# Reordering the hand-over from sparse attention to a recurrent stage, with the decay's sigmoid by Ln and Exp for the first two heads

### What is the reference?

```python
w_log = -softplus(-(w0 + tanh(pwd) @ w2)) - 0.5
decay = exp(-exp(w_log))
a = sigmoid(a0 + pad_ @ a2)
kk = pk * k_k;  kk = kk / maximum(sqrt(sum(kk * kk)), 1e-12)
k = pk * (1.0 + (a - 1.0) * k_a)
# per head and token:
#   state = state * decay + (state @ -kk) (kk * a)^T + v k^T;  y = state @ r
bonus = sum(r * k * r_k) * v

score = where(causal, sum_heads(wi * relu(qi @ ki)), -inf)
_, sel = top_k(score, 128)
logits = q_abs @ lat[sel] + rel_bias[...]
p = softmax(logits);  o = (p @ lat[sel]) @ w_uv
```

### What was edited?

For the first two heads ScalarE computes the decay's sigmoid as Exp(-Ln(1 + e)), in place of VectorE's addition and reciprocals. The floor under the root is taken ahead of the scan. GpSimd makes am ahead of k, and km and rt ahead of the after-sum. The table of Ln and Exp is loaded at the end of the sparse stage. In the sparse stage both copies of the turned probabilities come ahead of both exponentials, Tanh moves from the end to the first step, the search is spread over more steps, one more slot of projection steps follows the last transposition, and VectorE mixes the last unit.

```diff
@@ sparse_attention
-        rest, slots = NU * KT - sum(issue), 2 * STEPS + 1
+        rest, slots = NU * KT - sum(issue), 2 * STEPS + 2
@@ its TensorE
-                if t < STEPS:
-                    steps(part_at(t, 1))
+                steps(part_at(t, 1))
@@ its ScalarE
-                for h in range(2):
-                    if t:
-                        keep_pt(t - 1, h)
-                    if t < STEPS:
-                        exps(t, h)
+                if t == 0:
+                    act.wait_ge(s_mix, 1)
+                    wd = T.rw[0:HD, TILE0["wdad"], :]
+                    nc.scalar.activation(wd, wd, ACT.Tanh)
+                if t:
+                    keep_pt(t - 1, 0)
+                    keep_pt(t - 1, 1)
                 if t < STEPS:
                     for h in range(2):
+                        exps(t, h)
+                    for h in range(2):
                         divide(t, h)
-                    for u in done_at[part_at(t, 1)]:
-                        take(u)
-            act.wait_ge(s_mix, 1)
-            wd = T.rw[0:HD, TILE0["wdad"], :]
-            nc.scalar.activation(wd, wd, ACT.Tanh)
+                for u in done_at[part_at(t, 1)]:
+                    take(u)
+            nc.scalar.preload_act_table_set(LN_EXP_SET)
@@ its GpSimd: the split of the weights for unit 4 comes after unit 4's mix,
@@ and the three small operations on the vectors move to the last step
@@ its VectorE
+            search = {t: (2, 2) for t in range(HP)}
+            search.update({t: (1, 2 if t % 5 == 4 else 1) for t in range(HP, 3 * HP - 1)})
...
-                if t < 2 * HP:
-                    top_rounds(2)
+                early, late = search.get(t, (0, 0))
+                top_rounds(early)
                 if t < STEPS:
                     for h in range(2):
                         invert(t, h)
-                if t < 2 * HP:
-                    top_rounds(2)
+                top_rounds(late)
+            u = NU - 1
+            dve.wait_ge(s_pt_k, u + 1)
+            nc.vector.tensor_tensor(T.tile(plan[u][1]), now[:, (u - 4) % 2, :], before[:, (u - 4) % 2, :], ALU.add)
@@ recurrent
         POOL = ["sq", "ka", "k", "l_after", "am", "km", "bhm", "khm", "rt", "bonus"]
+        POOL0 = ["sq", "ka", "am", "k", "km", "rt", "l_after", "bhm", "khm", "bonus"]
+        SCAL0 = ["kq", "e_w", "ln_w", "sig_w", "e_a", "ln_a", "sig_a", "ln_s", "inv_s", "e_before", "e_neg", "dwc", "e_l",
+                 "e_after", "r_weighted"]
+        VECT0 = ["floor", "scan", "l_before", "kk", "b", "bm", "bonus"]
@@ its GpSimd
                 if name == "rt":
+                    pool.wait_ge(s_es, scaled(p, "e_l"))
@@ its ScalarE
-            nc.scalar.preload_act_table_set(LN_EXP_SET)
...
                     e(t[0][:, :], ps_e[:, :], ACT.Exp, scale=-1.0, bias=vec[:, W0, p:p + 1])
+                    if p == 0:
+                        act.wait_ge(s_es, scaled(0, "e_w"))
+                        e(t[0][:, :], t[0][:, :], ACT.Ln, bias=T.ones[:, 0:1])
+                        act.wait_ge(s_es, scaled(0, "ln_w"))
+                        e(t[0][:, :], t[0][:, :], ACT.Exp, scale=-1.0)
@@ its VectorE
-                    dve.wait_ge(s_ev, veced(p, "sig_w"))
-                    dve.wait_ge(s_piece, (SIG - 1) * (p + 1))
+                    if p:
+                        dve.wait_ge(s_ev, veced(p, "sig_w"))
+                        dve.wait_ge(s_piece, (SIG - 1) * p)
+                    else:
+                        dve.wait_ge(s_es, scaled(p, "sig_w"))
...
-            for x in ("sigma0", "sigma1", "sigma2", "root", "sigma3", "scan", "kk", "b", "bm"):
+            for x in ("root", "scan", "kk", "b", "bm"):
                 prepare(0, x)
```

More of the change, by code:

```diff
@@ L2315, in after @@
                 for u in done_at[pos]:
-                    if u + RING < NU:
+                    if u != 4 and u + RING < NU:
                         split_low(u + RING)
@@ L2322, in after @@
                                                 ALU.add).then_inc(s_mix, 1)
+                    if u == 4:
+                        split_low(u + RING)
             def mask(t, h):
@@ L2349, in _ @@
                     after(part_at(t, 1))
[L2350 to L2355, removed]
+                if t == STEPS - 1:
+                    pool.wait_ge(T.s_rvec, 16 * 9)
+                    g, vec = nc.gpsimd, T.rvec
+                    g.tensor_scalar(vec[:, OMKA, :], vec[:, KA, :], -1.0, 1.0, ALU.mult, ALU.add)
+                    g.tensor_scalar(vec[:, W0, :], vec[:, W0, :], -1.0, None, ALU.mult)
+                    g.tensor_scalar(vec[:, A0, :], vec[:, A0, :], -1.0, None, ALU.mult)
         @block.vector
@@ L2511, in recurrent @@
         POOL = ["sq", "ka", "k", "l_after", "am", "km", "bhm", "khm", "rt", "bonus"]
-        pooled = lambda p, name: len(POOL) * p + POOL.index(name) + 1
+        POOL0 = ["sq", "ka", "am", "k", "km", "rt", "l_after", "bhm", "khm", "bonus"]
+        pooled = lambda p, name: len(POOL) * p + (POOL if p else POOL0).index(name) + 1
         SCAL = ["kq", "e_w", "e_a", "ln_a", "sig_a", "ln_s", "inv_s", "e_before", "e_neg", "dwc", "e_l", "e_after",
                 "r_weighted"]
-        scaled = lambda p, name: len(SCAL) * p + SCAL.index(name) + 1
+        SCAL0 = ["kq", "e_w", "ln_w", "sig_w", "e_a", "ln_a", "sig_a", "ln_s", "inv_s", "e_before", "e_neg", "dwc", "e_l",
+                 "e_after", "r_weighted"]
+        scaled = lambda p, name: (len(SCAL0) + len(SCAL) * (p - 1) + SCAL.index(name) if p else SCAL0.index(name)) + 1
         VECT = ["one_w", "floor", "sig_w", "scan", "l_before", "kk", "b", "bm", "bonus"]
-        veced = lambda p, name: len(VECT) * p + VECT.index(name) + 1
+        VECT0 = ["floor", "scan", "l_before", "kk", "b", "bm", "bonus"]
+        veced = lambda p, name: (len(VECT0) + len(VECT) * (p - 1) + VECT.index(name) if p else VECT0.index(name)) + 1
         PROD = ["w", "a", "ss", "bonus"]
@@ L2822, in _ @@
             g.memset(geps[:, 0:1], GN_EPS).then_inc(s_geps, 1)
-            for name in POOL:
+            for name in POOL0:
                 prepare(0, name)
```

### Where does the old version spend its time?

How to read it: one execution, slowest core, us unless ns; L and a number is a source line. 1 busy time by engine, 2 the same in 40 slices (tenths; PEclk the granted TensorE clock), 3 DMA queues, 4 the chain that set the end, 5 groups by cost and what they waited for, 6 DMA issues and landing times. The chain is left out here.

```text
span 1618.6 us, 29747 instructions
## 1 busy us (share of the span) xinstructions
PE 1520.7 (94%) x11588; PEld 1218.7 (75%) x11588; DVE 804.2 (50%) x1936; ACT 772.5 (48%) x1557; POOL 782.5 (48%) x477
## 2 busy tenths in 40 slices
PE   5999999999999999899999998998968998899997
PEld 4888787878888788667777775676757886678876
DVE  4145455454545456344454323398247753354545
ACT  4654637364553643366665633346654432442322
POOL 4734436262534543466545443236657651475551
PEclk8999999999999999899999999999979999999999
DMA  6333132231413221454444115232010001333331
GB/s 140 110 88 108 53 95 85 76 108 53 121 40 108 64 84 53 89 161 145 137 139 123 53 53 157 52 73 59 8 29 3 4 17 28 79 105 97 97 93 53
DMA packets 239124, 130.98 MB, mean 81 GB/s; under 512 B 28646, under 2 KB 233518, under 8 KB 238968
## 3 DMA queue, kind: packets, MB, share of 16 engines
q1 hardware_dynamic: 231448, 114.09, 25.5%
q10 hardware_dynamic: 7536, 14.98, 3.2%
HBM read 126.62 MB, written 2.43 MB: 80 GB/s over the span
## 5 line engine op out<-in xcount | busy, mean ns | idle before, releaser
L1596 POOL TENSOR_TENSOR w_low<-a_w_raw,w_high 128x1024 fp32r<-128x1024 f32 x70 | 173.2, 2476 | 56.3 <-ACT w_high L1483 56.3
L314 PE MATMUL a_proj<-h_low,w_high 128*128 128x512 f32 x488 | 195.9, 402 | 1.2 <-POOL h_low L1614 1.2
L316 PE MATMUL a_proj<-h_high,w_high 128*128 128x512 f32 x488 | 192.1, 394 | 0.0
L315 PE MATMUL a_proj<-h_high,w_low 128*128 128x512 f32 x488 | 191.3, 392 | 0.0
L1609 POOL TENSOR_TENSOR a_sq_low<-a_sq,a_sq_high 128x512 fp32r<-128x512 f32 x48 | 62.9, 1310 | 249.8 <-ACT a_sq_high L1507 249.8
L895 POOL TENSOR_TENSOR w_low<-b_w_raw,w_high 128x1024 fp32r<-128x1024 f32 x40 | 100.4, 2511 | 97.2 <-ACT w_high L729 97.2
L314 PE MATMUL b_proj<-h_low,w_high 128*128 128x512 f32 x288 | 116.4, 404 | 1.4 <-POOL h_low L934 0.8
L316 PE MATMUL b_proj<-h_high,w_high 128*128 128x512 f32 x288 | 113.1, 393 | 0.0
L315 PE MATMUL b_proj<-h_high,w_low 128*128 128x512 f32 x288 | 113.1, 393 | 0.0
L314 PEld LDWEIGHTS a_proj<-h_low,w_high 128*128 128x128 f32 x488 | 91.7, 188 | 24.0 <-issue 1.4
L316 PEld LDWEIGHTS a_proj<-h_high,w_high 128*128 128x128 f32 x488 | 91.7, 188 | 20.3
(11 more groups left out here) (534 smaller groups left out, 4148.1 us busy)
## 6 DMA issues: line engine op xcount, KB each, us to landing
a_w_raw<-in_a_w_in_dram SPq DMA_DIRECT2D x78, 512.0 KB, 3.8
b_w_raw<-in_b_w_in_dram SPq DMA_DIRECT2D x30, 512.0 KB, 4.1
b_ada_w<-in_ada_w_dram ACTq DMA_DIRECT2D x24, 512.0 KB, 3.7
f_wt<-in_w_in_dram SPq DMA_DIRECT2D x19, 512.0 KB, 3.8
sparse_w_raw<-in_w_in_dram SPq DMA_DIRECT2D x17, 512.0 KB, 3.9
a_bias<-scr_a SPq DMA_DIRECT2D x32, 128.0 KB
a_w_raw<-in_a_w_out_dram SPq DMA_DIRECT2D x8, 512.0 KB, 4.3
b_w_raw<-in_b_w_out_dram SPq DMA_DIRECT2D x8, 512.0 KB, 4.2
```

The source lines that it names most:

```text
L314: nc.tensor.matmul(out, lh, rl, start=first, stop=False)
L315: nc.tensor.matmul(out, ll, rh, start=False, stop=False)
L316: return nc.tensor.matmul(out, lh, rh, start=False, stop=last)
L1596: nc.gpsimd.tensor_tensor(low(slot_of(b)), raw[:, n % RAW, :, :], high(slot_of(b)), ALU.subtract).then_inc(s_wl, 1)
```

### How long did it take before?

| what | value |
|---|---|
| measured time, median of 3 | 1619.67 us (1618.01 to 1620.99) |
| profiled execution | 1620.39 us, span 1618.6 us |
| TensorE (PE) busy | 1520.7 us, 94% |
| VectorE (DVE) busy | 804.2 us, 50% |
| ScalarE (ACT) busy | 772.5 us, 48% |
| GpSimd (POOL) busy | 782.5 us, 48% |
| DMA | 130.98 MB, mean 81 GB/s |

### What happened to the run time?

The edit hardly moved the run time (-0.21%).

| | before | after |
|---|---|---|
| measured time, median of 20 runs each | 1621.22 us | 1617.75 us |
| ratio | | 0.9979 (0.9972 to 0.9987) |
| profiled execution, span | 1618.6 us | 1613.9 us |
| TensorE busy | 1520.7 us | 1523.0 us |

The change makes the kernel 3.4 us faster (1621.22 x 0.0021, by the interval 2.1 to 4.5 us). The forecast was 7 to 8 us, that is 1612 us with a range of 1607 to 1616.5 us; 1617.75 us lies outside it.

The account below looks back on a forecast made before the run. The prediction took TensorE, busy 94% of the span, to bound the kernel. Its terms, 5 - 1 + 2.5 + 0.7, were summed to 7 to 8 us saved: 1612 us, range 1607 to 1616.5 us.

Parts of the forecast that it names:

- The copies ahead of the exponentials, the thinner search and the later projection steps save 5 us: Sparse stage: TensorE's waits for the second copy (7.3 us) and for VectorE (1.3 us) shrink; 5 us gained.
- Tanh at the first step costs 1 us: Sparse stage, first step: Tanh's table load in and Exp's back while VectorE is nearly full; 1 us charged.
- Without Tanh at the end, the stage boundary is 0.7 us shorter: Boundary from sparse to recurrent stage: 0.7 us kept because Tanh is gone from there.
- The first exponential starts 0.8 us sooner, bm 3.3 us sooner: Recurrent stage's start: no table load in front, ScalarE operations replace reciprocals and add; exponentials 0.8, bm 3.3 us sooner.
- Of that, 2.5 us are kept; GpSimd's train ends 1 us sooner and TensorE waits for it: Recurrent stage, am to bonus: two products join GpSimd's unbroken work, bonus ends about 1 us sooner; 2.5 us kept.
- The counter-case that was named: Table loads and mixed-tile wait stall ScalarE, VectorE passes it on, GpSimd keeps all recurrent gain: 1624 us; slower 0.03.

### Why was the prediction wrong, and where it was right?

**The main cause.** The entry of the recurrent stage is the start of TensorE's first product there; the after-sum is GpSimd's operation l_after; mt is the first of TensorE's 64 x 64 products for a pair of heads, nt the third. Bonus is the last operation of GpSimd's preparation; TensorE's product on it comes right ahead of the product on bhm. The sparse half of the change brought its gain, 4.8 us up to the entry, and 5.8 us when run alone with the table load (ratio 0.9964). The recurrent half, forecast to save 2.5 us more, costs about 2 us instead; run alone it had the ratio 1.0012 (0.9999 to 1.0026), which just reaches no change. It does so because GpSimd's new order puts the after-sum behind am, k, km and rt, ScalarE's next instruction in its program is the exponential of that sum, and the copy of mt stands behind it. nt can't start before that copy. ScalarE idled for 6.10 us, of which about the last 3.6 us with the first half of mt ready to be copied (an estimate: before the change that copy began 1.16 us after mt). TensorE paused 2.65 us, and its clock stayed at half until 21.8 us after the entry, against 17.2 us before. With the copy of mt put ahead of that exponential the kernel took 1615.57 us, and with the after-sum put back ahead of am 1615.6 us, against 1621.82 us of before beside them: 6.0 and 6.3 us gained in place of 3.4. Their intervals (0.9948 to 0.9978 and 0.9947 to 0.9976) overlap a little with that of the whole change (0.9972 to 0.9987); in both traces the pause ahead of nt is gone.

Point by point:

- *The copies ahead of the exponentials, the thinner search and the later projection steps save 5 us.* About right in sum (TensorE's last work came 5.7 us sooner), but the shares aren't as told. TensorE's wait for the second copy fell from 7.3 to 1.4 us. Most of the gain, 4.2 us, lies in steps 4 to 7, where VectorE had 4 search rounds each and now has 3, 2, 2 and 2: from the first exponential of step 4 to that of step 8 it was 27.93 us (1101.15 to 1129.08) and is 23.71 us (1101.35 to 1125.06). Before the change VectorE was busy there without a gap (19.38 us of the 20 from 1100 to 1120 us) and gave the pace, so the order of ScalarE's copies alone could not have shortened these steps; the thinner search had to come with it. The two were not run apart.
- *Tanh at the first step costs 1 us.* Too much. One table load of 1.28 us came ahead of Tanh, none behind it, and the first exponential came 0.15 us later (1079.23, was 1079.08). The Trainium skill says in "ScalarE: Activation LUTs", section "Table sets: the hidden batching unit", that Exp and Tanh lie in one set and need one load between them. By that rule the trace agrees.
- *Without Tanh at the end, the stage boundary is 0.7 us shorter.* Wrong in sign, small: TensorE's last work came 5.7 us sooner, the entry 4.9 us sooner. The table load of 1.28 us now ends the block there, at 1181.70 us; VectorE's last operation in it ended at 1181.12 us. So the 0.8 us that moving the load saves ahead of the first exponential is paid back with up to 0.6 us here. The errors of these three points cancel: 4.7 us were forecast up to the entry, 4.8 measured; that they agree so well is luck.
- *The first exponential starts 0.8 us sooner, bm 3.3 us sooner.* Right. Counted from the entry it is 1.16 us, was 1.98 us, and bm starts at 8.4 us, was 11.6 us. The floor under the root is no part of this: VectorE took it ahead of the scan before too.
- *Of that, 2.5 us are kept; GpSimd's train ends 1 us sooner and TensorE waits for it.* This is the step that failed, and the sum didn't follow its own reasoning: if TensorE waits for a train that ends 1 us sooner, 1 us is kept and not 2.5. By its own figures it is less still: am 3 us sooner, less two products of 1.3 to 1.5 us, leaves 0 to 0.4 us. GpSimd started bonus, the last operation of that train, only 0.1 us sooner after the entry, and TensorE did not wait for it: it was behind GpSimd, with bonus ended at 1201.90 us and its product begun at 1204.41 us. The prediction saw the after-sum move into GpSimd's train and asked only what the train then ends with. It did not ask who stands in line for the after-sum. ScalarE did, with TensorE's mt behind it. In place of 2.5 us gained, the product on bhm came 1.4 us later after the entry (22.9 us, was 21.5). The counter-case that was named, GpSimd's train keeping all of the gain, came true for bonus, but it gives no loss there.
- *What the clock does* was left out of the sum. Extra products that kept TensorE at 2.4 GHz, with ScalarE's wait left in, brought the product on bhm 2.2 us sooner in the trace (20.7 us after the entry, 22.9 without them), while nt started within 0.2 us of the same time. The timed gain, 1.3 us by the middles of 0.9971 and 0.9979, is inside the uncertainty.

The sum in the two traces: 4.8 us to the entry, minus 1.4 us from the entry to the fourth pair of heads (88.4 against 87.0 us), is 3.4 us, as in the timed ratio. That it fits to a tenth is in part chance, since the spans of these two executions differ by 4.7 us: in the stages behind, which the change doesn't touch, the lead is 3.6 us at one product (1393.6 and 1390.0 us), 6.2 at a later one (1436.4 and 1430.2 us) and 4.7 at the end.

What stays open: the faster preparation (mt 3.2 us sooner) never came through whole. Even with GpSimd's order of before, which gave the lowest ratio (1614.82 against 1620.88 us, 0.9956, 0.9934 to 0.9978), the lead over the sparse half alone is 0.4 us at the product on bhm (20.0 and 20.4 us after the entry), and the timed intervals don't separate the two. The traces give one reason: ScalarE now makes the sigmoid of the decay first, so ka starts 5.4 us after the entry in place of 4.0, and with k and the after-sum behind it am starts at 9.5 in place of 9.8 us. From am to bonus GpSimd works without a gap in both. No kernel was run with that train itself shortened. VectorE's program has a small line of the same kind: in the kernel after, the sigmoid was ready at 1185.84 us, but the scan began at 1187.23 us, behind the floor under the root, which waited for a product of TensorE at 1.2 GHz (2.05 us, ended at 1186.59 us). How much of these 1.4 us could be had was not run.

### What carries over to other kernels?

When an operation is moved back in one engine's order, look up every engine whose next instruction needs it, and then what stands behind that instruction in program order: the cost is paid by the last in that line, here a copy that needs nothing of the moved sum. Among operations of one engine, put those into an idle stretch that fit in it, even if they are needed late: here am began 1.7 us sooner with two others pushed behind it (7.8 in place of 9.5 us after the entry), and the end of the train 1.3 us later (bonus at 18.1 in place of 16.8 us). And where TensorE starts from idle, count the first products at half clock and keep them unbroken: in the two kernels with a pause of 2.65 us ahead of nt the full clock came back 11.7 and 12.4 us after mt had begun, in the five without it 3.0 to 5.6 us after.

### What did the runs show of the hardware?

TensorE's granted clock was 0.50 (1.2 GHz) while it had little work in the preparation, and the same 32 products of 64x64 took 1.97 us at 0.50 and 1.15 us at 1.00. It came back after unbroken work: about 4 us after the start of mt in the kernel before, but 11.7 us after it (1192.71 to 1204.4 us) in the kernel after, where the pause of 2.65 us lies between. The Trainium skill, "TensorE: Matmul & The Clock Gate", section "What's actually happening", says that the slow state is the default and that activity releases it; by that rule the traces agree, as the run with extra products does, which was at 1.00 from 5 us after the entry on.

When the clock fell near the entry differed from execution to execution of the same instructions: in six kernels with the same sparse stage it fell between 0.4 us before the entry and 6.2 us after it. In the kernel after the products on r_e and r_g at the entry ran at full clock, with ScalarE's order changed far behind them they ran at half, and the first exponential came 2.1 us after the entry in place of 1.2 us. So a difference of 0.9 us between two single traces behind the entry can come from this alone.
